# Cross-attention moved ahead of the gated-linear-attention loop, and the pool branch's gate units placed into that loop

## The chip, the cores and the metric

One Trainium2 chip, all 8 cores. Each core handles one element of the batch (4096 x 1024 floats), with no exchange between cores. The metric is the device time of the slowest core, in microseconds.

## The reference

One layer of a streaming encoder: a half-step SwiGLU feed-forward, a token mixer, a second half-step feed-forward and a final norm, each with RMS norms before and after. The mixer, where the change lies, computes from the normed input h:

```python
q, k, v, g_out, f_low, p_in, xq, gates = split(h @ w_in)
# A: per 64-frame chunk: state = decay * state + k^T v ;  o = q @ state
o   = rms_norm(gla_chunked(q, k, v, log_a)) * silu(g_out);   y_a = o @ w_up_gla
# B: trailing means over 2/4/8/16 frames minus the frame, a 128x128 map per group
y_b = multiscale_pool(p_in, w_pool, pool_scale) @ w_up_pool
# C: 4 heads, 256 memory tokens
y_c = memory_cross_attention(xq, rms_norm(mem), w_mem_kv) @ w_up_xattn
gt  = sigmoid(gates)                       # three gates of 1024 channels
merged = gt[0]*y_a + gt[1]*y_b + gt[2]*y_c;  y = merged @ w_o
```

## The kernel before

A core works through its 4096 frames in 8 tiles of 512 frames. In each tile the order is: first feed-forward, mixer, second feed-forward. Every operation is recorded by a helper (`mm` for TensorE at L231, `act` for ScalarE at L208, `tt` and `stt` for VectorE at L215 and L211, `dma` at L205) in one global program order. Each engine then executes its own operations strictly in the order in which they were recorded. Before an operation it waits on semaphores for the operations of other engines that it depends on. So the place in the program sets the order on every engine.

Weights come as slabs of up to 1 MB into a ring of five slots (`load_w`), issued from GpSimd's queue. A slab is issued when the last user of its slot is done. In the first tile weights are read as float32 from the inputs and cast on the way, and SyncE writes the cast slab to a scratch area in HBM; later tiles read that copy. PSUM has eight banks, handed out in rotation by `bank()`.

The mixer of a tile runs in this order: q; the low-rank input of the decay and the pool input; per block of 128 frames the decay, v and k; the output gates (SiLU, `sgT`); the attention queries (`xqT`); the trailing means on VectorE in `plA` and `plB`; four matmuls with `w_pool` and their copies into `mixedT`. Then comes the chunk loop over eight chunks of 64 frames. In turn c, TensorE computes the key-value products of chunk c+1 (`gla_U`), VectorE updates the float32 state of four heads, ScalarE copies each to bf16 (`state16`, one buffer), TensorE multiplies them with q (eight matmuls of 64 columns), and ScalarE copies the output into `oT` (which lies in the space of `uT`, and has that name in the trace). Behind each odd chunk stands one attention head:

```python
if c % 2 == 1:
    xattn_head(c // 2)
```

A head takes two score matmuls, two exponentials on ScalarE (`PT`), two matmuls for the denominator and two for the values, a logarithm and an exponential on ScalarE for the reciprocal, and a product on VectorE.

After the loop the output of the loop is normalised (squares on ScalarE, sums by a matmul with ones, logarithm and exponential) and multiplied with `sgT` into `ogT`, which has the name v_tm in the trace. Then the merge runs over two column groups jg of 512 channels, and in each over the branches in the order pool (1), attention (2), GLA (0). For each of the four 128-channel pieces of a branch, called a unit here, eight matmuls give the gate `bz`, four (pool, attention) or eight (GLA) give the branch's projection `by`, ScalarE computes the sigmoid, and VectorE multiplies, and from the second branch on also adds into `macc`, which lies in `plA`.

Of the kernel before, what the change touches and what calls it, by code (L numbers as in the profile page):

```python
# [7 lines left out]
BF16 = mybir.dt.bfloat16  # L8
AF = mybir.ActivationFunctionType
ALU = mybir.AluOpType  # L10
# [3 lines left out]
T = 512  # L14
# [98 lines left out]
def build_nc(ntiles=NT, stages=("ffn1", "mix", "ffn2", "final")):  # L113
    nc = bass.Bass("TRN2", target_bir_lowering=False)

    def din(name, shape):
        return nc.dram_tensor(name, shape, F32, kind="ExternalInput").ap()
# [7 lines left out]
    w_in = din("w_in", [D, INW])  # L125
# [4 lines left out]
    w_up_gla = din("w_up_gla", [D, D])  # L130
    w_up_pool = din("w_up_pool", [512, D])
    w_up_xattn = din("w_up_xattn", [512, D])
# [13 lines left out]
    with ExitStack() as es:  # L146
        def sb(name, shape, dt):
            return es.enter_context(nc.sbuf_tensor(name, shape, dt))
# [3 lines left out]
        hT = sb("hT", [128, 8, T], BF16)  # L152
# [9 lines left out]
        tmpf = sb("tmpf", [128, 2, T], F32)  # L162
        identf = sb("identf", [128, 128], F32)
        identb = sb("identb", [128, 128], BF16)
        ones_bf = sb("ones_bf", [128, 128], BF16)
# [10 lines left out]
        Vt = sb("Vt", [128, 2, 512], BF16)  # L176
# [5 lines left out]
        ogT = v_flat[:].rearrange("p (j t) -> p j t", j=8)  # L182
        sgT = sb("sgT", [128, 8, T], BF16)
        xqT = sb("xqT", [128, 4, T], BF16)
        pT_ext = sb("pT_ext", [128, 4, 16 + T], F32)
        plA = sb("plA", [128, 4, 16 + T], F32)
        plB = sb("plB", [128, 4, 16 + T], F32)
        mixedT = sb("mixedT", [128, 4, T], BF16)
# [2 lines left out]
        dec = sb("dec", [128, NB, 8], F32)  # L191
        state32 = sb("state32", [128, 4, 256], F32)
        state16 = sb("state16", [128, 1, 4, 256], BF16)
        PT = sb("PT", [128, 2, T], BF16)
        sigt = satmp
        memnT = ogT[:, :, 0:MEM]
        macc = plA[:, :, 0:T]
        mergedT = sgT

        ps = [es.enter_context(nc.psum_tensor(f"ps{i}", [128, 512], F32)) for i in range(8)]  # L200
# [6 lines left out]
        def act(out, in_, func, reads, writes, **kw):  # L207
            S.op("act", lambda h: h.activation(out=out, in_=in_, func=func, **kw), reads, writes)  # L208
# [5 lines left out]
        def tt(out, in0, in1, op, reads, writes):  # L214
            S.op("dve", lambda h: h.tensor_tensor(out=out, in0=in0, in1=in1, op=op), reads, writes)  # L215
# [14 lines left out]
        def mm(out, lhsT, rhs, start, stop, reads, writes):  # L230
            S.op("pe", lambda h: h.matmul(out, lhsT=lhsT, rhs=rhs, start=start, stop=stop), reads, writes)  # L231
# [7 lines left out]
        def bank():  # L239
            for i in range(8):  # L240
                b = (bank_ctr[0] + i) % 8
                if not bank_live[b]:
                    bank_live[b] = True
                    bank_ctr[0] = b + 1
                    return b
            raise AssertionError("no free PSUM bank")

        def rel(*bs):
            for b in bs:
                assert bank_live[b]  # L250
                bank_live[b] = False
# [6 lines left out]
        def load_w(W, k0, nk, c0, ncols):  # L258
            s = slab_ctr[0] % NSLOT
            slab_ctr[0] += 1  # L260
            view = wring[:, s, 0:nk, 0:ncols]
            key = (id(W), k0, nk, c0, ncols)
            if key in scr_index:
                i = scr_index[key]
                src = wscr[i, :, 0:nk * ncols].rearrange("p (k n) -> p k n", k=nk)
                dma("pool", view, src, [("scr", i)], [("w", s)])
                return wring, s
            src = W[k0 * 128:(k0 + nk) * 128, c0:c0 + ncols].rearrange("(k p) n -> p k n", p=128)
            dma("pool", view, src, (), [("w", s)])
            if scr_on[0] and ntiles > 1:  # L270
                i = len(scr_index)
                assert i < NSCR
                scr_index[key] = i
                dst = wscr[i, :, 0:nk * ncols].rearrange("p (k n) -> p k n", k=nk)
                dma("sp", dst, view, [("w", s)], [("scr", i)])
            return wring, s

        UT16 = [("uT", j) for j in range(16)]
        PSK = lambda b: ("ps", b)
        HT_ALL = [("hT", b) for b in range(NB)]  # L280
# [49 lines left out]
        if "mix" in stages:  # L330
# [12 lines left out]
            for hh in range(4):  # L343
                bk = bank()
# [6 lines left out]
            for blk in range(2):  # L351
                bk = bank()
# [109 lines left out]
        def mixer(t):  # L462
            sc = 128.0 ** -0.5
            wr, s = load_w(w_in, 0, 8, 0, 512)
            for hh in range(4):
                bk = bank()
# [6 lines left out]
            bk = bank()  # L473
# [4 lines left out]
            for g in range(4):  # L478
                bk = bank()
# [7 lines left out]
            for b in range(NB):  # L487
                pb = 0
                bk = bank()
# [12 lines left out]
                bk = bank()  # L502
# [18 lines left out]
            for gh in range(2):  # L521
                wr, s = load_w(w_in, 0, 8, 2048 + gh * 512, 512)
                for jj in range(4):
                    bk = bank()
# [6 lines left out]
            for hh in range(4):  # L531
                bk = bank()
# [11 lines left out]
            for g in range(4):  # L544
                src = plA if g in (0, 2) else plB
                w = float(2 ** (g + 1))
# [6 lines left out]
            for g in range(4):  # L553
                bk = bank()
# [2 lines left out]
                rel(bk)  # L557
            vcopy(pT_ext[:, :, 0:16], pT_ext[:, :, T:T + 16], PT_ALL, PT_ALL)

            def xattn_head(hh):  # L560
                pp = hh % 2
                for mc in range(2):
                    bk = bank()
                    mm(ps[bk][:], KT[:, hh, mc * 128:(mc + 1) * 128], xqT[:, hh, :], True, True, ["KT", ("xq", hh)],
                       [PSK(bk)])
                    act(PT[:, mc, :], ps[bk][:], AF.Exp, [PSK(bk)], [("PT", mc)])
                    rel(bk)
                bd = bank()
                for mc in range(2):
                    mm(ps[bd][:], ones_bf[:], PT[:, mc, :], mc == 0, mc == 1, ["ones", ("PT", mc)], [PSK(bd)])  # L570
                bv = bank()
                for mc in range(2):
                    mm(ps[bv][:], Vt[:, mc, hh * 128:(hh + 1) * 128], PT[:, mc, :], mc == 0, mc == 1,
                       ["Vt", ("PT", mc)], [PSK(bv)])
                act(ps[bd][:], ps[bd][:], AF.Ln, [PSK(bd)], [PSK(bd)])
                act(tmpf[:, pp, :], ps[bd][:], AF.Exp, [PSK(bd)], [("tmpf", pp)], scale=-1.0)
                tt(xqT[:, hh, :], ps[bv][:], tmpf[:, pp, :], ALU.mult, [PSK(bv), ("tmpf", pp)], [("xq", hh)])
                rel(bd, bv)

            def gla_U(c):  # L580
                b = c // 2
# [29 lines left out]
            for c in range(8):  # L611
                bus_cur = bus_next
                if c < 7:
                    bus_next = gla_U(c + 1)
                gla_rest(c, bus_cur)
                if c % 2 == 1:
                    xattn_head(c // 2)
            OT_ALL = [("oT", c) for c in range(8)] + UT16
            obanks = []
            for hh in range(4):  # L620
                for e in range(2):
                    act(qT[:, (hh % 2) * 2 + e, :], oT[:, hh * 2 + e, :], AF.Square, OT_ALL, [("qT", (hh % 2) * 2 + e)])
                bk = bank()
# [6 lines left out]
            for hh in range(4):  # L630
                bk = obanks[hh]
# [4 lines left out]
                    tt(ogT[:, he, :], tmpf[:, e, :], sgT[:, he, :], ALU.mult, [("tmpf", e), ("sg", he)],  # L636
                       [("og", he), ("v", he // 2)])
                rel(bk)
            ups = [(w_up_gla, ogT, "og", 8), (w_up_pool, mixedT, "mixed", 4), (w_up_xattn, xqT, "xq", 4)]
            for jg in range(2):  # L640
                for step, i in enumerate((1, 2, 0)):
                    Wu, src, skey, nk = ups[i]
                    wrg, sg_ = load_w(w_in, 0, 8, 4112 + i * 1024 + jg * 512, 512)
                    wru, su = load_w(Wu, 0, nk, jg * 512, 512)
                    for jj in range(4):
                        j = jg * 4 + jj
                        bz = bank()
                        for k in range(8):
                            mm(ps[bz][:], wrg[:, sg_, k, jj * 128:(jj + 1) * 128], hT[:, k, :], k == 0, k == 7,
                               [("w", sg_)] + HT_ALL, [PSK(bz)])  # L650
                        by = bank()
                        for k in range(nk):
                            mm(ps[by][:], wru[:, su, k, jj * 128:(jj + 1) * 128], src[:, k, :], k == 0, k == nk - 1,
                               [("w", su), (skey, k)] + ([("v", k // 2)] if i == 0 else []), [PSK(by)])
                        sp_ = (i * 4 + jj) % 2
                        act(sigt[:, sp_, :], ps[bz][:], AF.Sigmoid, [PSK(bz)], [("sa", sp_)])
                        rel(bz)
                        if step == 0:
                            tt(macc[:, jj, :], sigt[:, sp_, :], ps[by][:], ALU.mult, [("sa", sp_), PSK(by), "plA"],
                               [("macc", jj), "plA"])  # L660
                        else:
                            tt(tmpf[:, sp_, :], sigt[:, sp_, :], ps[by][:], ALU.mult, [("sa", sp_), PSK(by)],
                               [("tmpf", sp_)])
                            if step == 1:
                                tt(macc[:, jj, :], macc[:, jj, :], tmpf[:, sp_, :], ALU.add,
                                   [("macc", jj), ("tmpf", sp_), "plA"], [("macc", jj), "plA"])
                            else:
                                tt(mergedT[:, j, :], macc[:, jj, :], tmpf[:, sp_, :], ALU.add,
                                   [("macc", jj), ("tmpf", sp_), "plA"], [("sg", j)])
                        rel(by)  # L670
            table_prefetch()
            out_and_post(t, w_o, mergedT, "sg", 8, "mix_post_g", 1.0, make_prenorm_tail(t, "ffn2_pre_g"))

# [123 lines left out]
```

How the kernel before makes its waits and increments, by code:

```python
    def run_engine(self, e, h):  # L87
        waited = {}
        for rec in self.ops[e]:
            need = {}
            for (de, di) in rec["deps"]:
                s, v = self.ops[de][di]["tok"]
                if need.get(s, (None, 0))[1] < v:
                    need[s] = (s, v)
            if rec["dma"] and rec["pre"][1] > 0:
                s, v = rec["pre"]
                if need.get(s, (None, 0))[1] < v:
                    need[s] = (s, v)
            for s, (_, v) in need.items():
                if waited.get(s, 0) < v:
                    h.wait_ge(s, v)
                    waited[s] = v
            ins = rec["fn"](h)
            if rec["dma"]:
                ins.then_inc(rec["tok"][0], 16)
            elif rec["marked"]:
                ins.then_inc(rec["tok"][0], 1)
        for k in range(min(self.ndma[e], NDMASEM)):
            n = (self.ndma[e] - 1 - k) // NDMASEM + 1
            h.wait_ge(self.dmasems[e][k], 16 * n)
```

## Time and profile before

| | |
|---|---|
| median of 3 runs (lowest, highest) | 4328.25 us (4240.08, 4479.09) |
| profiled execution | 4254.36 us |
| its span on the slowest core | 4252.8 us |
| spans of the eight cores | 4226.6 to 4252.8 us |
| TensorE matmul busy | 3502.5 us, 82% |
| ScalarE busy | 1316.7 us, 31% |
| VectorE busy | 1254.4 us, 29% |
| mean granted TensorE clock, slowest core | 0.871 |
| one tile (tiles 1 to 6) | about 508 us |

The profile is one execution on the slowest core. Times inside it count from the first instruction. The rows below are from the third tile (its mixer lies near 1354 to 1585 us) and from the first tile. A clock of 1.00 is 2.4 GHz and 0.50 is 1.2 GHz. Ends of matmuls are modelled, so the distance between the starts of two groups tells more than the stated duration of one.

### The profile page before, as it was taken

What the parts mean: (1) busy time and instruction counts of PE and PEld (TensorE: products, weight loads), DVE (VectorE), ACT (ScalarE), POOL (GpSimd) and SP (SyncE); (2) the same over time, 40 slices, a digit from 0 to 9 for tenths busy, and PEclk for the clock granted to TensorE, in tenths of its full rate; (3) what the DMA queues carried; (4) which work ended last, traced back from release to release, by engine and by line L of the source; (5) the groups of instructions that cost most, each with busy time, mean ns of one, the idle gap of its engine ahead of it and who ended that gap; (6) DMA issues with size and microseconds to landing.
All of it is one profiled execution on the core that took longest, in us unless ns stands there. A gap on an engine that the chain in (4) does not pass through costs nothing.

```text
span 4252.8 us, 47891 instructions; the slowest of 8 cores (4226.6 to 4252.8 us)
## 1 busy us (share of the span) xinstructions
PE 3502.5 (82%) x15904; PEld 1584.3 (37%) x15904; DVE 1254.4 (29%) x1925; ACT 1316.7 (31%) x2665; POOL 502.7 (12%) x583
## 2 busy tenths in 40 slices
PE   5787686888888779887789887888888878988778
PEld 2233232343333334343334433344333333434333
DVE  2124212224232332224322243222422234122432
ACT  2134212243222522234222342224322253223522
POOL 1010011101111011110111101110101101111011
PEclk9787788989989789897899878898988979989789
DMA  9997997625466146552466424762437614555245
GB/s 198 223 182 147 217 209 225 215 70 149 130 197 203 50 159 192 165 165 84 146 215 184 144 76 142 227 200 89 130 120 222 198 60 156 169 168 176 84 139 168
DMA packets 264049, 679.55 MB, mean 160 GB/s; under 512 B 13297, under 2 KB 127217, under 8 KB 262786
## 3 DMA queue, kind: packets, MB, share of 16 engines
q0 software_dynamic: 188848, 556.18, 47.1%
q1 hardware_dynamic: 74962, 120.31, 9.6%
q8 instruction: 135, 2.21, 0.2%
q14 instruction: 104, 0.85, 0.1%
HBM read 661.89 MB, written 72.38 MB: 173 GB/s over the span
## 4 chain that ended last, share of the span: by engine, by line
PE 70%; DMA 11%; ACT 8%; DVE 5%; issue 5%; DVEq 0%; ACTq 0%; SPq 0%; POOLq 0%
PE ps L231 70%; DMA wscr<-wring 2%; ACT hbuf L208 2%; ACT hT L208 2%; DVE tmpf L211 2%; DMA xres<-x 1%; DMA wring<-ffn_w_out 1%; DMA y<-xres 1%; DMA wring<-ffn_w_in 1%; ACT ps L208 1%; DVE xres L211 1%; DVE hbuf L211 1%; ACT state L208 1%; DVE state L211 1%; DMA wring<-wscr 1%
## 5 line engine op out<-in xcount | busy, mean ns | idle before, releaser
L231 PE MATMUL ps<-hT,wring 128*128 128x512 bf16 x8512 | 1975.2, 393 | 41.4 <-ACT hT L208 30.6
L231 PEld LDWEIGHTS ps<-hT,wring 128*128 128x128 bf16 x8512 | 854.4, 101 | 1120.8 <-issue 228.4
L205 POOL DMA_DIRECT2D wring<-wscr x518 | 449.6, 868 | 3219.8 <-PE ps L231 3119.0
L208 ACT ACTIVATE satmp<-ps 128x512 f32<-128x512 f32 x544 | 324.9, 597 | 1408.8 <-PE ps L231 1403.0
L231 PE MATMUL ps<-wring,uT 128*128 128x512 bf16 x2816 | 636.1, 389 | 51.7 <-DMA wring<-ffn_w_out 37.6
L215 DVE TENSOR_TENSOR uT<-satmp,ps 128x512 bf16<-128x512 f32 x352 | 242.1, 688 | 1047.0 <-PE ps L231 1011.5
L231 PE MATMUL ps<-identb,hbuf 128*128 128x128 bf16 x784 | 90.8, 291 | 442.0 <-DVE hbuf L211 437.1
L231 PEld LDWEIGHTS ps<-wring,uT 128*128 128x128 bf16 x2816 | 279.8, 100 | 405.5 <-issue 102.2
L208 ACT ACTIVATE hbuf<-ps 128x512 bf16<-128x512 f32 x192 | 112.4, 596 | 432.4 <-PE ps L231 432.4
L231 PEld LDWEIGHTS ps<-identb,hbuf 128*128 128x128 bf16 x784 | 71.0, 130 | 465.7 <-issue 464.0
L208 ACT ACTIVATE hbuf<-xres 128x1024 bf16<-128x1024 f32 x130 | 136.5, 1051 | 180.6 <-DVE xres L211 171.9
L215 DVE TENSOR_TENSOR ssq<-ssp 128x2 f32<-128x2 f32 x48 | 7.7, 161 | 623.9 <-ACT hbuf L208 623.9
L208 ACT ACTIVATE hT<-ps 128x512 bf16<-128x512 f32 x192 | 110.6, 596 | 236.2 <-PE ps L231 224.3
L231 PE MATMUL ps<-wring,hT 128*128 128x512 bf16 x768 | 177.3, 381 | 0.0
L215 DVE TENSOR_TENSOR tmpf<-satmp,ps 128x512 f32<-128x512 f32 x128 | 88.0, 688 | 226.7 <-PE ps L231 220.6
L211 DVE SCALAR_TENSOR_TENSOR tmpf<-ps,rs,gbuf 128x512 f32<-128x512 f32 x192 | 143.3, 747 | 35.7 <-ACT rs L208 35.7
L211 DVE SCALAR_TENSOR_TENSOR xres<-tmpf,xres 128x512 f32<-128x512 f32 x192 | 133.0, 693 | 22.1 <-DVE tmpf L211 0.9
L231 PE MATMUL ps<-v_tm,wring 128*128 128x512 bf16 (+1 forms) x544 | 129.3, 384 | 9.1 <-DMA wring<-w_up_gla 7.8
L231 PE MATMUL ps<-qT,state 128*128 128x64 bf16 x512 | 63.7, 215 | 87.2 <-ACT state L208 77.2
L211 DVE SCALAR_TENSOR_TENSOR hbuf<-xres,rs,gbuf 128x1024 bf16<-128x1024 f32 x98 | 121.5, 1281 | 33.9 <-ACT rs L208 28.8
L211 DVE SCALAR_TENSOR_TENSOR state<-state,dec,ps 128x256 f32<-128x256 f32 x256 | 103.6, 475 | 91.5 <-PE ps L231 86.1
L231 PE MATMUL ps<-wring,sgT 128*128 128x512 bf16 x512 | 116.4, 389 | 14.5 <-DMA wring<-wscr 13.9
(95 smaller groups left out, 2004.0 us busy)
## 6 DMA issues: line engine op xcount, KB each, us to landing
wring<-wscr POOLq DMA_DIRECT2D x395, 1024.0 KB, 8.2
wscr<-wring SPq DMA_DIRECT2D x45, 1024.0 KB, 16.6
wring<-wscr POOLq DMA_DIRECT2D x60, 768.0 KB, 7.8
wring<-wscr POOLq DMA_DIRECT2D x56, 512.0 KB, 5.3
wring<-ffn_w_in POOLq DMA_DIRECT2D x20, 1024.0 KB, 28.0
xres<-x SPq DMA_DIRECT2D x32, 512.0 KB, 9.5
y<-xres SPq DMA_DIRECT2D x32, 512.0 KB, 4.0
wring<-w_in POOLq DMA_DIRECT2D x13, 1024.0 KB, 21.2
```

Source lines behind the costliest of these rows:

```text
L205: S.op(eng, lambda h: h.dma_start(out=out, in_=in_), reads, writes, dma=True)
L208: S.op("act", lambda h: h.activation(out=out, in_=in_, func=func, **kw), reads, writes)
L211: S.op("dve", lambda h: h.scalar_tensor_tensor(out=out, in0=in0, scalar=scalar, in1=in1, op0=op0, op1=op1), reads, writes)
L215: S.op("dve", lambda h: h.tensor_tensor(out=out, in0=in0, in1=in1, op=op), reads, writes)
L231: S.op("pe", lambda h: h.matmul(out, lhsT=lhsT, rhs=rhs, start=start, stop=stop), reads, writes)
```

## The change

The attention head is cut into scores and values, with a second pair of `PT` buffers, and all four heads are recorded ahead of the chunk loop. The body of the merge becomes a function, `merge_unit`. Its eight pool units are recorded in the chunk loop, one behind each chunk: chunks 0 to 3 take the units of jg 0, chunks 4 to 7 those of jg 1. The sums of jg 1 lie in `plB`. What is left behind the normalisation are the attention and GLA branches of both column groups. The number of matmuls, of VectorE operations and of weight slabs stays the same.

```diff
-        PT = sb("PT", [128, 2, T], BF16)
+        PT = sb("PT", [128, 2, 2, T], BF16)
...
+            for hh in range(4):
+                xattn_scores(hh)
+                xattn_pv(hh)
...
+            def merge_slabs(i, jg):
+                Wu, src, skey, nk = ups[i]
+                wrg, sg_ = load_w(w_in, 0, 8, 4112 + i * 1024 + jg * 512, 512)
+                wru, su = load_w(Wu, 0, nk, jg * 512, 512)
+                return (wrg, sg_, wru, su)
+
+            def merge_unit(step, i, jg, jj, slabs):
...
+                mbuf = plA if jg == 0 else plB
+                mk = "plA" if jg == 0 else "plB"
+                macc_j = mbuf[:, jj, 0:T]
+                bz = bank()
+                for k in range(8):
+                    mm(ps[bz][:], wrg[:, sg_, k, jj * 128:(jj + 1) * 128], hT[:, k, :], k == 0, k == 7,
+                       [("w", sg_)] + HT_ALL, [PSK(bz)])
+                by = bank()
+                for k in range(nk):
+                    mm(ps[by][:], wru[:, su, k, jj * 128:(jj + 1) * 128], src[:, k, :], k == 0, k == nk - 1,
+                       [("w", su), (skey, k)] + ([("v", k // 2)] if i == 0 else []), [PSK(by)])
+                sp_ = (i * 4 + jj) % 2
+                act(sigt[:, sp_, :], ps[bz][:], AF.Sigmoid, [PSK(bz)], [("sa", sp_)])
+                rel(bz)
+                if step == 0:
+                    tt(macc_j, sigt[:, sp_, :], ps[by][:], ALU.mult, [("sa", sp_), PSK(by), mk], [("macc", j), mk])
...
                 gla_rest(c, bus_cur)
-                if c % 2 == 1:
-                    xattn_head(c // 2)
+                if c % 4 == 0:
+                    pslabs = merge_slabs(1, c // 4)
+                merge_unit(0, 1, c // 4, c % 4, pslabs)
...
             for jg in range(2):
-                for step, i in enumerate((1, 2, 0)):
-                    Wu, src, skey, nk = ups[i]
-                    wrg, sg_ = load_w(w_in, 0, 8, 4112 + i * 1024 + jg * 512, 512)
-                    wru, su = load_w(Wu, 0, nk, jg * 512, 512)
+                for step, i in ((1, 2), (2, 0)):
+                    slabs = merge_slabs(i, jg)
                     for jj in range(4):
...
+                        merge_unit(step, i, jg, jj, slabs)
```

## Rows read from the trace of the kernel before

**Rows 1.** The page: busy time and share; chain that ended last, by engine.

```profile
PE 3502.5 (82%) x15904; PEld 1584.3 (37%) x15904; DVE 1254.4 (29%) x1925; ACT 1316.7 (31%) x2665; POOL 502.7 (12%) x583
...
PE 70%; DMA 11%; ACT 8%; DVE 5%; issue 5%; DVEq 0%; ACTq 0%; SPq 0%; POOLq 0%
```

**Rows 2.** Third tile: stretch us, busy PE, PEld, DVE, ACT, POOL, clock, DMA share, GB/s.

```profile
1402.80:1423.50 20.70, 20.70 (x97) 9.37 (x96) 10.17 (x11) 7.74 (x12) 4.17 (x5) 1.00 0.63 203
...
1437.60:1447.00 9.40, 6.57 (x30) 2.65 (x30) 3.79 (x10) 6.13 (x15) 0.00 (x0) 0.50 0.00 1
...
1463.50:1475.00 11.50, 4.21 (x9) 1.04 (x10) 7.73 (x12) 8.12 (x15) 0.00 (x0) 0.50 0.00 0
```

**Rows 3.** TensorE in time order: start, us, instructions, [idle before <-releaser], third tile.

```profile
1424.41 0.60 PE L231 MATMUL ps<-v_tm,kt_lo 128*128 128x256 bf16 x4
...
1427.17 1.13 PE L231 MATMUL ps<-qT,state 128*128 128x64 bf16 x8 [1.72 <-ACT state L208]
...
1433.33 1.07 PE L231 MATMUL ps<-PT,ones_bf 128*128 128x512 bf16 x2 [1.83 <-ACT PT L208]
...
1437.60 1.44 PE L231 MATMUL ps<-qT,state 128*128 128x64 bf16 x8 [1.50 <-ACT state L208]
1438.86 1.04 PE L231 MATMUL ps<-v_tm,kt_lo 128*128 128x256 bf16 x4
...
1474.91 3.57 PE L231 MATMUL ps<-hT,wring 128*128 128x512 bf16 x8
1478.31 1.03 PE L231 MATMUL ps<-mixedT,wring 128*128 128x512 bf16 x4
1479.18 1.89 PE L231 MATMUL ps<-hT,wring 128*128 128x512 bf16 x8
...
1481.77 1.89 PE L231 MATMUL ps<-hT,wring 128*128 128x512 bf16 x8
```

**Rows 4.** ScalarE in time order, same stretch.

```profile
1424.31 2.42 ACT L208 ACTIVATE mixedT<-ps,psc_t 128x512 bf16<-128x512 f32 x4
...
1431.29 1.28 ACT L208 ACT_TABLE_LOAD   x1
1432.59 1.08 ACT L208 ACTIVATE PT<-ps 128x512 bf16<-128x512 f32 x2
...
1435.17 0.60 ACT L208 ACTIVATE tmpf<-ps 128x512 f32<-128x512 f32 x1
...
1463.83 1.14 ACT L208 ACTIVATE qT<-uT 128x512 bf16<-128x512 f32 x2
```

**Rows 5.** VectorE in time order, same stretch.

```profile
1424.91 1.66 DVE L211 SCALAR_TENSOR_TENSOR state<-state,dec,ps 128x256 f32<-128x256 f32 x4 [10.98 <-PE ps L231]
1427.20 1.66 DVE L211 SCALAR_TENSOR_TENSOR state<-state,dec,ps 128x256 f32<-128x256 f32 x4 [0.63 <-ACT state L208]
1435.87 0.69 DVE L215 TENSOR_TENSOR xqT<-ps,tmpf 128x512 bf16<-128x512 f32 x1 [7.01 <-ACT tmpf L208]
1436.48 3.21 DVE L211 SCALAR_TENSOR_TENSOR state<-state,dec,ps 128x256 f32<-128x256 f32 x8
```

**Rows 6.** All engines in time order: a pool unit of the merge at full clock.

```profile
1513.11 0.60 ACT L208 ACTIVATE satmp<-ps 128x512 f32<-128x512 f32 x1 [2.86 <-PE ps L231]
...
1513.71 1.89 PE L231 MATMUL ps<-hT,wring 128*128 128x512 bf16 x8
1514.12 0.69 DVE L215 TENSOR_TENSOR plA<-satmp,ps 128x512 f32<-128x512 f32 x1 [1.24 <-PE ps L231]
```

**Rows 7.** GpSimd's queue in time order, third tile: slab loads.

```profile
1486.85 1.77 POOL L205 DMA_DIRECT2D wring<-wscr  x2 [61.64 <-PE ps L231]
```

**Rows 8.** TensorE in time order, first tile: groups that waited longest for weights.

```profile
449.26 3.57 PE L231 MATMUL ps<-v_tm,wring 128*128 128x512 bf16 x8 [7.78 <-DMA wring<-w_up_gla]
...
488.51 9.84 PE L231 MATMUL ps<-wring,sgT 128*128 128x512 bf16 x32 [13.89 <-DMA wring<-wscr]
```

**Rows 9.** First tile, a stretch in the normalisation (columns as in group 2).

```profile
370.00:380.00 10.00, 5.71 (x14) 1.78 (x15) 9.12 (x14) 6.20 (x12) 0.00 (x0) 0.54 0.00 1
```

More of the change, by code:

```diff
@@ L565, in xattn_head, with xattn_pv @@
                        [PSK(bk)])
-                    act(PT[:, mc, :], ps[bk][:], AF.Exp, [PSK(bk)], [("PT", mc)])
+                    act(PT[:, pp, mc, :], ps[bk][:], AF.Exp, [PSK(bk)], [("PT", pp, mc)])
                     rel(bk)
+            def xattn_pv(hh):
+                pp = hh % 2
                 bd = bank()
                 for mc in range(2):
-                    mm(ps[bd][:], ones_bf[:], PT[:, mc, :], mc == 0, mc == 1, ["ones", ("PT", mc)], [PSK(bd)])
+                    mm(ps[bd][:], ones_bf[:], PT[:, pp, mc, :], mc == 0, mc == 1, ["ones", ("PT", pp, mc)], [PSK(bd)])
                 bv = bank()
                 for mc in range(2):
-                    mm(ps[bv][:], Vt[:, mc, hh * 128:(hh + 1) * 128], PT[:, mc, :], mc == 0, mc == 1,
-                       ["Vt", ("PT", mc)], [PSK(bv)])
+                    mm(ps[bv][:], Vt[:, mc, hh * 128:(hh + 1) * 128], PT[:, pp, mc, :], mc == 0, mc == 1,
+                       ["Vt", ("PT", pp, mc)], [PSK(bv)])
                 act(ps[bd][:], ps[bd][:], AF.Ln, [PSK(bd)], [PSK(bd)])
@@ L578, in xattn_head @@
                 rel(bd, bv)
+            for hh in range(4):
+                xattn_scores(hh)
+                xattn_pv(hh)
+            ups = [(w_up_gla, ogT, "og", 8), (w_up_pool, mixedT, "mixed", 4), (w_up_xattn, xqT, "xq", 4)]
+            def merge_slabs(i, jg):
[4 more added lines that the diff above has]
+            def merge_unit(step, i, jg, jj, slabs):
+                Wu, src, skey, nk = ups[i]
+                wrg, sg_, wru, su = slabs
+                j = jg * 4 + jj
+                mbuf = plA if jg == 0 else plB
[14 more added lines that the diff above has]
+                    tt(macc_j, sigt[:, sp_, :], ps[by][:], ALU.mult, [("sa", sp_), PSK(by), mk], [("macc", j), mk])
+                else:
+                    tt(tmpf[:, sp_, :], sigt[:, sp_, :], ps[by][:], ALU.mult, [("sa", sp_), PSK(by)], [("tmpf", sp_)])
+                    if step == 1:
+                        tt(macc_j, macc_j, tmpf[:, sp_, :], ALU.add, [("macc", j), ("tmpf", sp_), mk], [("macc", j), mk])
+                    else:
+                        tt(mergedT[:, j, :], macc_j, tmpf[:, sp_, :], ALU.add, [("macc", j), ("tmpf", sp_), mk],
+                           [("sg", j)])
+                rel(by)
             def gla_U(c):
@@ L638, in mixer @@
                 rel(bk)
-            ups = [(w_up_gla, ogT, "og", 8), (w_up_pool, mixedT, "mixed", 4), (w_up_xattn, xqT, "xq", 4)]
             for jg in range(2):
-                for step, i in enumerate((1, 2, 0)):
-                    Wu, src, skey, nk = ups[i]
-                    wrg, sg_ = load_w(w_in, 0, 8, 4112 + i * 1024 + jg * 512, 512)
-                    wru, su = load_w(Wu, 0, nk, jg * 512, 512)
+                for step, i in ((1, 2), (2, 0)):
+                    slabs = merge_slabs(i, jg)
                     for jj in range(4):
[L646 to L670, printed above, removed]
+                        merge_unit(step, i, jg, jj, slabs)
             table_prefetch()
```

2 lines of the change are left out of this document (1 added, 1 removed).

## The prediction

> **What bounds the kernel now.** I began with the page and then followed one tile in order of time. TensorE is busy for 82% of the span and makes up 70% of the chain that ended last [rows 1]. TensorE sets the time of the whole kernel, but not of the stretch that is changed. The stretches of the third tile's mixer show it [rows 2]. In the 20.7 us before the pool matmuls TensorE is always busy at full clock. In two turns of the chunk loop with an attention head it is busy for 6.57 of 9.40 us, and its granted clock is 0.50. In the normalisation behind the loop it is busy for 4.21 of 11.50 us, at 0.50. The stretch from the first state matmul (1424.41) to the first gate matmul (1474.91) takes 50.5 us [rows 3]. The question is whether eight gate units, 2.59 us each at full clock (1481.77 less 1479.18), disappear into its gaps [rows 3].
>
> The queues of the three engines tell what makes the gaps [rows 3 to 5]. A chunk begins with VectorE's first state update (1436.48). The four bf16 copies follow on ScalarE, the output matmuls start at 1437.60, and TensorE is free of them at 1438.86: 2.38 us. An attention head is a chain of its own: exponentials at 1432.59, denominator matmuls at 1433.33, a logarithm, the reciprocal until 1435.77 (1435.17 + 0.60), then VectorE's product at 1435.87.
>
> **Part 1, attention hoisted.** The same instructions run, now without chunks between the heads. ScalarE gets to them when its four pool copies are done (1424.31 + 2.42 = 1426.73), and the table load for Exp takes 1.28, so the first exponential starts near 1428.0 [rows 4]. The next head's score matmuls stand right behind the last head's value matmuls on TensorE and are done while ScalarE works, so heads follow one another at ScalarE's pace: 1435.77 less 1432.59 = 3.18 us each, 12.7 for four. The second pair of PT buffers shortens nothing, because ScalarE's own order puts logarithm and reciprocal ahead of the next exponentials. After the last reciprocal (1440.7) VectorE's product starts 0.10 later, and the first state update 0.61 behind it (1436.48 less 1435.87) [rows 4, 5]. So the first update comes at about 1441.5, **17.1 us** behind 1424.41. It came at 1424.91 before.
>
> **Part 2, one gate unit per chunk.** This is the part that decides. In program order VectorE now has: four updates of chunk c, the product of unit c, four updates of chunk c+1. The product needs the last matmul of unit c, and unit c stands on TensorE behind the output matmuls of chunk c, which need the updates of chunk c. So everything is in one chain. What is queued behind the waiting product are the next chunk's updates, and for them wait ScalarE's copies and TensorE's next output matmuls. One turn is: 2.38 from first update to free TensorE; the unit's twelve matmuls, 2.59 at full clock; 0.41 until the product starts (1514.12 less 1513.71, when the next matmul issued) [rows 6]; 0.61 until the next update. That is **6.0 us** at full clock. At half clock eight matmuls take 3.40 (1478.31 less 1474.91) in place of 1.73 (two thirds of 2.59) [rows 3], twelve take 5.1, and the turn is 8.5. Only the sigmoid and the output copy are hidden, under the unit's last four matmuls; the one piece of TensorE work that fills the gap is the state matmuls of chunk c+2. A bare turn in the old loop was 2.29 (1427.20 less 1424.91) [rows 5], so a unit adds 3.7 us to it where it cost 2.59 before. The unit is not hidden, and it brings a round trip over VectorE with it.
>
> **The clock in the loop.** No row of before shows this mix. The nearest on the low side is the old loop, which had lost the full clock by its third chunk, with waits of at most 1.83 us before a group of matmuls [rows 2, 3]. On the high side stands any run of matmuls without a gap: behind the normalisation the first eight are slow and the rest are fast. The new loop has 4 us of dense matmuls and then some 2 us with hardly any, so it lies between. I take three slow groups of eight among the eight chunks, the first chunk among them (it follows the attention chain, which ran at 0.50): 3 x 1.7 = 5.1 us. The bounds are one group (1.7) and all eight units slow (8.5 us a turn).
>
> **Part 3, function tables.** Sigmoid in the loop needs its table, the normalisation's logarithm needs the other one back, and the merge needs Sigmoid's again: two loads more in each tile, 1.28 us each, and ScalarE's next instruction started 1.30 after this load's start [rows 4]. The load in the loop is mostly covered by slow matmuls in the first chunk (0.2 us shows; at full clock 0.9). The one before the normalisation is on its chain: 1.3. The last one is where the only one was. The Trainium skill (ScalarE: Activation LUTs, What ACT_TABLE_LOAD costs) gives about 2.66 us for a switch, a drain of about 1.38 us included. By that the estimate for the exposed switch would be 2.7 in place of 1.3 and the whole 4333 us; the rows show no such drain in ScalarE's queue.
>
> **Part 4, weight loads.** The same slabs are loaded in another order. In the third tile the loads queue on GpSimd had nothing to issue for 61.64 us, until the first gate unit released its slots [rows 7]. All five slots are filled in time for the loop in either order, and after the loop the first four slabs needed lie ready. I put this at nothing in tiles 1 to 7. If that cover were gone, a wait like the 7.78 us that tile 0 shows for a slab would stand in each tile [rows 8]. SyncE's queue issues nothing in this stretch but tile 0's copies to scratch, which follow the loads' order.
>
> **The sum for a steady tile.** Before: 50.5 + 8 x 2.59 = 71.2. After: 17.1 (attention) + 7 x 6.0 (seven turns) + 5.1 (clock) + 0.2 + 5.0 (last chunk to the end of its sigmoid: 2.38 + 2.59, since a sigmoid ends, at 1513.11 + 0.60, just when the matmul behind the unit issues [rows 6]; the squares start there) + 11.1 (first square 1463.83 to first gate matmul 1474.91) + 1.3 (table) = 81.8. The slow first gate unit behind the normalisation stands on both sides. That is **+10.6 us** a tile, +74 for tiles 1 to 7.
>
> **Tile 0** is another matter: there the DMA engines are the bound, and TensorE waited 7.78 and 13.89 us for them at the end of the mixer [rows 8], after the transfers had lain idle in the normalisation (share 0.00) [rows 9]. Slots now come free inside the loop, so transfers start again sooner, but only for two slabs at a time, and they pause again until the loop ends, so I expect most of the idle time to be moved and not removed. I take -5 us; the bounds are -20 (most of the two waits, 21.7, goes) and +11 (as any other tile).
>
> **Forecast**: the profiled execution took 4254.4 us (span 4252.8, and 1.6 around it). 4254.4 + 74 - 5 = **4323 us**, 1.6% slower. The median shown is 4328 from 4240, 4328 and 4479, so the profiled execution stands near the fastest; my sum goes from it. Some 2% is what a measurement of this kernel can tell from no change.
>
> **Rivals.**
> - *The clock holds.* Waits inside the new loop are about 1.7 us with dense matmuls between them, and in the third tile it held at full speed through a wait of 1.72 at 1427.17. Against it: it fell behind a 1.83 us wait in the same loop [rows 3]. Then only the first chunk is slow: 3.4 us less in each tile, +7.2, and 4254 + 50 - 5 = 4299. The Trainium skill (TensorE: Matmul & The Clock Gate, Why this matters for your kernels) puts the loss of the clock down to long idle gaps between bursts, which would speak for this case; the fall behind a 1.83 us wait speaks against that rule.
> - *The clock stays low*, as in the old loop's middle (0.50). Turns of 8.5, and a last chunk of 6.7 (2.38 + 3.40 for the gate, the sigmoid, and what lies between): 17.1 + 59.5 + 0.2 + 6.7 + 11.1 + 1.3 = 95.9, +24.7 a tile, 4254 + 173 - 5 = 4422. For it: at half clock a turn's gaps are unchanged. Against it: the first gate unit behind the normalisation had the full clock back after its eight matmuls [rows 3], and a turn has twelve and more in a row.
> - *The units do hide*, the faster side. It takes VectorE's updates of chunk c+1 running while TensorE works on unit c, at the queue of VectorE: then TensorE's own work is the turn, 1.13 (outputs) + 0.43 (state matmuls, four of 256 columns, a sixth of the unit's columns) + 2.59 = 4.1 [rows 3]. The sum is 17.1 + 28.7 + 1.7 + 0.2 + 5.0 + 12.4 = 65.1, -6.1 a tile, 4254 - 43 - 5 = 4206. It decides once a turn is below 5.1 us. Against it stands the queue order, which the old loop shows at work: the updates of 1436.48 waited for the attention product at 1435.87, which had waited 7.01 us [rows 5].
> - *Tile 0 gives more or less* than I take: 4308 to 4339, inside the forecast's own spread.
>
> **Chances**: forecast 0.40, clock holds 0.28, clock low 0.21, units hide 0.06, and 0.05 for something else. Range 4270 to 4425: it takes in the clock cases with tile 0's bounds and leaves out the hidden units. Over 2% slower means above 4339: the low clock and the upper edge of the forecast (more than four slow groups), 0.30. Over 2% faster (below 4169) needs hidden units and more, 0.04. Within 2%: 0.66.
>
> **What the changed profile would show.** Step 1: four heads some 3.2 us apart and the first state update about 17 us behind the first pool matmuls' end. Step 2: first updates of successive chunks 6.0 to 8.5 us apart, and VectorE idle before each unit's product, released by TensorE; an update that starts before the previous unit's product would prove me wrong. The clock: the granted clock in the loop, about 0.85. Tables: two loads more in each tile. In tile 0, the waits for w_up_gla and the scratch copy of w_o shorter.

## The result, and the profile after

The changed kernel takes 4332.11 us in the median of 10 runs, the kernel before 4249.41 in 10: 1.95% slower (ratio 1.0195, 95% interval 1.0182 to 1.0208). Single executions of either kernel in which the cores of one die run at a lower clock are left out of the ratios here. The profiled execution took 4329.49 us.

The page of the changed kernel, the lines that answer to [rows 1]:

```profile
PE 3496.3 (81%) x15904; PEld 1583.4 (37%) x15904; DVE 1253.2 (29%) x1925; ACT 1353.0 (31%) x2681; POOL 502.7 (12%) x583
...
PE 67%; DMA 12%; ACT 9%; DVE 6%; issue 5%; DVEq 0%; ACTq 0%; SPq 0%; POOLq 0%
```

TensorE's busy time is 6.2 us less while the span grew by 75.2 (4328.0 less 4252.8). The time went into waits. In the chain TensorE's share fell from 70% to 67%, and ScalarE, VectorE and the DMA transfers gained a point each. ScalarE has 16 more instructions, the two table loads in each of eight tiles.

The mixer of the third tile, TensorE in order of time, as in [rows 3]:

```profile
1426.80 1.03 PE L231 MATMUL ps<-mixedT,wpool 128*128 128x512 bf16 x4
1427.66 0.59 PE L231 MATMUL ps<-xqT,KT 128*128 128x512 bf16 x2
1432.03 1.07 PE L231 MATMUL ps<-PT,ones_bf 128*128 128x512 bf16 x2 [3.77 <-ACT PT L208]
...
1446.77 1.89 PE L231 MATMUL ps<-hT,wring 128*128 128x512 bf16 x8
1448.49 1.03 PE L231 MATMUL ps<-mixedT,wring 128*128 128x512 bf16 x4
1449.35 0.60 PE L231 MATMUL ps<-v_tm,kt_lo 128*128 128x256 bf16 x4
1452.57 0.56 PE L231 MATMUL ps<-qT,state 128*128 128x64 bf16 x4 [2.62 <-ACT state L208]
...
1475.14 0.22 PE L231 MATMUL ps<-qT,state 128*128 128x64 bf16 x2 [1.53 <-ACT state L208]
...
1476.49 1.89 PE L231 MATMUL ps<-hT,wring 128*128 128x512 bf16 x8
1478.21 1.03 PE L231 MATMUL ps<-mixedT,wring 128*128 128x512 bf16 x4
1479.08 0.60 PE L231 MATMUL ps<-v_tm,kt_lo 128*128 128x256 bf16 x4
1481.13 0.22 PE L231 MATMUL ps<-qT,state 128*128 128x64 bf16 x2 [1.46 <-ACT state L208]
...
1482.38 3.45 PE L231 MATMUL ps<-hT,wring 128*128 128x512 bf16 x8
1485.66 1.03 PE L231 MATMUL ps<-mixedT,wring 128*128 128x512 bf16 x4
...
1488.60 0.22 PE L231 MATMUL ps<-qT,state 128*128 128x64 bf16 x2 [1.47 <-ACT state L208]
...
1511.96 3.62 PE L231 MATMUL ps<-hT,wring 128*128 128x512 bf16 x8
```

Read the starts of the output matmuls (qT,state). From 1475.14 to 1481.13 is a turn of 5.99 us whose unit ran at full clock; from 1481.13 to 1488.60 is one of 7.47 whose first eight matmuls ran slow (3.45 us in place of 1.89). VectorE in the same stretch, as in [rows 5]:

```profile
1450.73 0.69 DVE L215 TENSOR_TENSOR plA<-satmp,ps 128x512 f32<-128x512 f32 x1 [4.74 <-ACT satmp L208]
1451.33 1.65 DVE L211 SCALAR_TENSOR_TENSOR state<-state,dec,ps 128x256 f32<-128x256 f32 x4
1458.23 0.69 DVE L215 TENSOR_TENSOR plA<-satmp,ps 128x512 f32<-128x512 f32 x1 [5.24 <-PE ps L231]
1458.83 1.65 DVE L211 SCALAR_TENSOR_TENSOR state<-state,dec,ps 128x256 f32<-128x256 f32 x4
```

VectorE waits 5.24 us for the unit's last matmul, and only then do the next chunk's updates run. That is the chain which the prediction described. ScalarE's two added table loads, around the first unit and in the normalisation:

```profile
1448.73 1.28 ACT L208 ACT_TABLE_LOAD   x1 [1.18 <-PE ps L231]
...
1499.84 1.14 ACT L208 ACTIVATE qT<-uT 128x512 bf16<-128x512 f32 x2
...
1501.58 1.28 ACT L208 ACT_TABLE_LOAD   x1 [0.60 <-PE ps L231]
```

The stretches: attention, loop, and normalisation (columns as in [rows 2]):

```profile
1427.66:1444.34 16.68, 9.79 (x33) 3.22 (x31) 2.68 (x4) 12.55 (x21) 0.74 (x1) 0.80 0.20 64
1444.34:1500.00 55.66, 38.93 (x184) 17.20 (x184) 17.43 (x40) 23.38 (x50) 1.88 (x3) 0.85 0.10 29
1500.00:1512.00 12.00, 4.05 (x10) 0.95 (x10) 7.67 (x12) 8.91 (x15) 1.55 (x2) 0.61 0.53 177
```

From the pool matmuls' end to the first merge matmul the changed kernel takes 1511.96 less 1427.66 = 84.3 us. The kernel before takes 50.5 there and 20.7 for its eight units later, 71.2 together. So this tile lost 13.1 us in the mixer.

One tile of one core can mislead here, because the slow groups do not fall on the same units everywhere. In the 56 chunk loops of tiles 1 to 7 on all eight cores, 35 have five units whose gate matmuls ran slow, 16 have six and 5 have seven; the mean turn is 7.04 us, and a turn behind the first whose unit ran at full clock takes 6.04.

### The profile page after: what moved, and what is told of

The parts are those of the page before. It is cut to its first block, busy times and chain, and to the rows that moved or that the text cites. A ratio compares the mean times of both kernels' runs of the same rounds, so it can differ in the third digit from the quotient of the medians.

```text
span 4328.0 us, 47643 instructions; the slowest of 8 cores (4303.9 to 4328.0 us)
## 1 busy us (share of the span) xinstructions
PE 3496.3 (81%) x15904; PEld 1583.4 (37%) x15904; DVE 1253.2 (29%) x1925; ACT 1353.0 (31%) x2681; POOL 502.7 (12%) x583
## 4 chain that ended last, share of the span: by engine, by line
PE 67%; DMA 12%; ACT 9%; DVE 6%; issue 5%; DVEq 0%; ACTq 0%; SPq 0%; POOLq 0%
PE ps L231 67%; DMA wscr<-wring 3%; ACT hbuf L208 2%; DVE tmpf L211 2%; ACT hT L208 2%; DMA wring<-ffn_w_out 2%; DMA wring<-ffn_w_in 2%; ACT state L208 1%; DMA xres<-x 1%; DVE state L211 1%; DMA y<-xres 1%; DVE xres L211 1%; ACT ps L208 1%; DVE hbuf L211 1%; DMA wring<-w_in 1%
## 5 line engine op out<-in xcount | busy, mean ns | idle before, releaser
L231 PE MATMUL ps<-hT,wring 128*128 128x512 bf16 x8512 | 2009.4, 398 | 50.3 <-ACT hT L208 31.1
L208 ACT ACTIVATE state<-state 128x256 bf16<-128x256 f32 x256 | 100.8, 416 | 98.3 <-DVE state L211 97.2
```

## The experiments

Each kernel was timed side by side with the kernel before. "Mixer" is, in the second or third tile, the time from the four pool matmuls to the first matmul with w_o: 122.1 us before, 135.65 (1562.45 less 1426.80) in the changed kernel. The table has its mean, and the mean length of a tile from pool matmuls to pool matmuls, over tiles 1 to 7 (1 to 6 for the length) of all eight cores of the profiled execution.

| kernel | mixer, us | tile, us |
|---|---|---|
| before | 122.2 | 505.7 |
| changed | 135.8 | 518.0 |
| hoist_only | 118.9 | 502.4 |
| units_only | 144.5 | 528.0 |
| defer_product | 115.2 | 498.3 |
| exp_gate | 132.3 | 516.3 |
| short_unit | 129.5 | 513.0 |
| fill_gap | 128.5 | 511.6 |
| norm_fill | 111.5 | 494.8 |
| all_filled | 105.2 | 487.5 |
| order_three | 100.5 | 482.8 |
| order_two | 103.7 | 486.5 |

**hoist_only** undoes the units: heads ahead of the loop, all merge units behind it.

```diff
-                if c % 4 == 0:
-                    pslabs = merge_slabs(1, c // 4)
-                merge_unit(0, 1, c // 4, c % 4, pslabs)
...
-                for step, i in ((1, 2), (2, 0)):
+                for step, i in ((0, 1), (1, 2), (2, 0)):
```

> All four heads ahead of the chunk loop, the pool units back in the merge. Theory (the loss is in the loop with units, the hoist itself gains): 16.7 us to the first state update as in the changed kernel, eight turns of 2.29, normalisation 11.1, together 46.1 in place of 50.5 us: about 4 us less in each tile, some 4215 to 4225 us. Rival (the hoist costs, because the heads lose the chunks as cover): 4250 us or more.

Measured: ratio to before 0.993 (0.9904 to 0.9956), runs of 4217 to 4231 us; mixer 118.7. The hoist gains 3.4 us a tile. The loss is not in it.

**units_only** undoes the hoist: heads back behind the odd chunks, each followed by a unit.

```diff
-            for hh in range(4):
-                xattn_scores(hh)
-                xattn_pv(hh)
...
                 gla_rest(c, bus_cur)
+                if c % 2 == 1:
+                    xattn_scores(c // 2)
+                    xattn_pv(c // 2)
```

> One pool unit behind each chunk, the heads left behind the odd chunks. Theory: it loses what the changed kernel loses, and the 4 us a tile of the hoist, and Exp and Sigmoid now alternate, some six table loads more in each tile at 1.28 us: 4327 + 30 + 50 = about 4400 us. Rival (the loss of the changed kernel comes from the hoist): below 4327 us.

Measured: 4422 us in one run (no interval), 137 table loads where the changed kernel has 81, seven more in a tile. Without the hoist the units would have cost more still, 8.7 us a mixer. The edit takes away the hoist's own gain and adds the table loads together, so the run does not tell the two apart.

**defer_product** changes one place in one queue: the product stands in `gla_rest`, behind the next chunk's four updates.

```diff
                 if step == 0:
-                    tt(macc_j, sigt[:, sp_, :], ps[by][:], ALU.mult, [("sa", sp_), PSK(by), mk], [("macc", j), mk])
+                    def product():
+                        tt(macc_j, sigt[:, sp_, :], ps[by][:], ALU.mult, [("sa", sp_), PSK(by), mk],
+                           [("macc", j), mk])
+                        rel(by)
+                    return product
...
                 rel(*bus)
+                if product is not None:
+                    product()
                 bo = bank()
```

> The changed kernel with one difference in order: the product of unit c on VectorE is recorded behind the state updates of chunk c+1. Theory (VectorE's queue makes one chain of unit and chunk): the updates run beside the unit's matmuls, a turn falls from 7.0 to about 4.3 us, some 20 us less in each tile: about 4190 us, below the kernel before. Rival (a turn is long because of the clock and the table loads, not the queue): less than 3 us a tile, above 4305 us.

Measured: ratio to before 0.9806 (0.9732 to 0.9881), runs of 4176 to 4179 us; mixer 115.3 (1511.93 less 1396.65). All engines of this kernel in order of time, one turn (weight loads left out):

```profile
1425.33 0.60 PE L231 MATMUL ps<-v_tm,kt_hi 128*128 128x256 bf16 x4
1425.73 0.69 DVE L215 TENSOR_TENSOR plA<-satmp,ps 128x512 f32<-128x512 f32 x1 [2.06 <-PE ps L231]
1425.88 1.03 PE L231 MATMUL ps<-qT,state 128*128 128x64 bf16 x8
1426.34 1.65 DVE L211 SCALAR_TENSOR_TENSOR state<-state,dec,ps 128x256 f32<-128x256 f32 x4
1426.81 1.89 PE L231 MATMUL ps<-hT,wring 128*128 128x512 bf16 x8
...
1428.53 1.03 PE L231 MATMUL ps<-mixedT,wring 128*128 128x512 bf16 x4
1428.79 0.60 ACT L208 ACTIVATE satmp<-ps 128x512 f32<-128x512 f32 x1 [1.14 <-PE ps L231]
1429.29 1.32 ACT L208 ACTIVATE state<-state 128x256 bf16<-128x256 f32 x4
1429.40 0.60 PE L231 MATMUL ps<-v_tm,kt_lo 128*128 128x256 bf16 x4
...
1429.84 1.13 PE L231 MATMUL ps<-qT,state 128*128 128x64 bf16 x8
```

The updates at 1426.34 run beside the unit's matmuls at 1426.81. The turn is 1429.84 less 1425.88 = 3.96 us, TensorE has no wait in it, and its unit runs at full clock. The mean granted clock of the loops is 0.96, where the changed kernel has 0.84, so the 20.6 us by which the mean mixer is shorter hold both the shorter chain and the clock that comes back with it. The order of one VectorE instruction decides between 1.9% slower and 1.9% faster. The queue is the cause: both kernels have 81 table loads and the same hoist. What moves along with the instruction is only the release of its PSUM bank.

**exp_gate** asks for the price of the table loads (a different function in the pool gates).

```diff
-                act(sigt[:, sp_, :], ps[bz][:], AF.Sigmoid, [PSK(bz)], [("sa", sp_)])
+                act(sigt[:, sp_, :], ps[bz][:], AF.Exp if step == 0 else AF.Sigmoid, [PSK(bz)], [("sa", sp_)])
```

> The changed kernel with Exp in place of Sigmoid in the pool branch's gates (a different function is computed there), so that no function table changes inside the loop or before the normalisation: eight loads a tile where there are ten. Theory (a load costs what the rows show, 1.0 in the first turn and 1.3 before the normalisation): 2.3 us a tile, about 4310 us. Rival (a switch costs a drain as well, 2.66 us each, as the Trainium skill's ScalarE: Activation LUTs, What ACT_TABLE_LOAD costs, has it): 4 to 5 us a tile, about 4290 us.

Measured: ratio to before 1.0147 (1.0069 to 1.0224), runs of 4321 to 4338 us. That interval holds the changed kernel's 1.0195, so the total decides nothing. The profiled execution is the slowest of these, 4338 us. The stages decide, and they have to be taken over all cores, since a slow unit can hide the load in any one tile. From the first square to the first merge matmul it takes 10.7 us in the mean (in the third tile 10.65, 1516.75 to 1527.40) against 12.0 in the changed kernel (12.12, 1499.84 to 1511.96): 1.3 us less, the load alone. No drain of 1.38 us, as the Trainium skill (ScalarE: Activation LUTs, What ACT_TABLE_LOAD costs) has it, shows there. The first turn in the third tile was longer (7.65, from 1461.80 to 1469.45, against 6.99), because its unit ran slow and the changed kernel's did not. Like with like, a first turn whose unit ran at full clock takes 5.95 to 6.00 us here (16 loops) and 6.99 to 7.10 in the changed kernel (8 loops), so 1.0 less; where the gate matmuls took 2.5 to 2.9 us it is 7.6 against 7.8 to 8.2. So the load costs the theory's 1.3 and 1.0, the second only at full clock, and the rival is out. The mixer is 3.5 us shorter, with fewer slow units in it, but a tile only 1.7.

**short_unit** takes four of eight gate matmuls away (a gate from half of h).

```diff
-                for k in range(8):
+                ng = 4 if step == 0 else 8
+                for k in range(ng):
```

> The changed kernel with four of the eight gate matmuls of each pool unit left out (the gate is computed from half of h). Theory (a unit's matmuls lie fully in the turn): four matmuls are 0.86 us at full clock and 1.7 at half, eight times a tile, 7 to 13 us less in each tile: 4225 to 4270 us. Rival (the units are hidden and something else sets the turn): no change, above 4315 us.

Measured: ratio to before 1.0114 (1.0086 to 1.0142), from 4303 us. That is 0.8% less than the changed kernel, some 34 us, where 60 to 100 were expected; the mixer is 6.3 us shorter and a tile 5.0, where 7 to 13 were expected. The rival (no change) is out. The loop's stretch in the third tile of this kernel:

```profile
1443.00:1496.00 53.00, 38.44 (x150) 15.55 (x153) 17.41 (x40) 24.49 (x51) 2.54 (x3) 0.57 0.10 30
```

The granted clock is 0.57 where it was 0.85 in the changed kernel. This is the lowest of the 56 loops: their mean is 0.74 (the changed kernel's 0.84), and the mean turn is 6.45 us against 7.04. The missing matmuls are partly paid back by slower ones. The unit lies in the turn, but its price cannot be read without the clock.

**fill_gap** does the opposite: work added into the waits.

```diff
+                if c > 0:
+                    bf = bank()
+                    for _ in range(6):
+                        mm(ps[bf][:], ones_bf[:], hT[:, 0, :], True, True, ["ones"] + HT_ALL, [PSK(bf)])
+                    rel(bf)
```

> The changed kernel with six extra matmuls of 512 columns on TensorE in turns 1 to 7, just ahead of the output matmuls (their result is not used). They take 1.3 us at full clock and lie in waits of 1.3 to 2.0 us. Theory (some five of eight units run slow because the clock falls in those waits, 1.5 us each): the clock holds after the first chunks, turns fall from 7.0 to about 6.1, 6 us less in each tile, about 4280 us. Rival (the clock in the loop does not hang on the filling of the waits): the extra matmuls only cost, 4327 us or more.

Measured: 4283 and 4294 us in two runs, beside 4253 to 4265 of the kernel before (no interval). Two successive units, TensorE in order of time:

```profile
1466.69 1.89 PE L231 MATMUL ps<-hT,wring 128*128 128x512 bf16 x8
1468.42 1.03 PE L231 MATMUL ps<-mixedT,wring 128*128 128x512 bf16 x4
1469.28 0.60 PE L231 MATMUL ps<-v_tm,kt_lo 128*128 128x256 bf16 x4
1469.72 1.46 PE L231 MATMUL ps<-hT,ones_bf 128*128 128x512 bf16 x6
1471.34 0.22 PE L231 MATMUL ps<-qT,state 128*128 128x64 bf16 x2 [0.17 <-ACT state L208]
...
1472.58 1.89 PE L231 MATMUL ps<-hT,wring 128*128 128x512 bf16 x8
```

Forty-two useless matmuls in each tile make the kernel faster than the changed one: the turn is 5.89 us (1472.58 less 1466.69), at full clock. The first turn stays slow (8.0 in the mean, like the changed kernel's), the other six fall from 6.9 to 6.0, and the loops' clock rises from 0.84 to 0.97. The rival is out. So the loss has two layers: the chain (5.9 where TensorE's work is 4.0), and the clock that falls in the chain's waits (1.1 a turn).

**norm_fill** is defer_product with three attention-branch units in the normalisation's waits. It also records each head's products with `sgT` right behind that head's sums, where they stood behind all four.

```diff
+            xslabs = merge_slabs(2, 0)
             for hh in range(4):
...
                 rel(bk)
+                if hh < 3:
+                    held.append(unit_mm(2, 0, hh, xslabs))
+            for jj in range(3):
+                bz, by = held[jj]
+                unit_sig(2, jj, bz)
+                unit_prod(1, 2, 0, jj, by)
```

> defer_product, and in the normalisation behind the loop, where TensorE waits 2 to 3 us before each pair of matmuls with ones, the matmuls of three attention-branch units are recorded between them; their sigmoids and products follow after the last exponential. Theory (a unit hides where no engine's queue puts it into the chain): 7.8 us of matmuls move into waits, the first merge unit no longer runs slow (1.7), some 2 us come back as a wait for PSUM banks: 7.5 us less in each tile, about 4120 us. Rival (the sums of squares are held up by the units on TensorE): 4160 us or more.

Measured: ratio to before 0.9771 (0.9746 to 0.9796), runs of 4158 to 4167 us; mixer 109.8 in the third tile and 111.5 in the mean, 3.7 less than defer_product. Right in kind, and half of the 7.5 us expected. The end of the normalisation, TensorE alone:

```profile
1460.71 1.89 PE L231 MATMUL ps<-hT,wring 128*128 128x512 bf16 x8
1462.44 1.03 PE L231 MATMUL ps<-xqT,wring 128*128 128x512 bf16 x4
1463.30 0.59 PE L231 MATMUL ps<-qT,ones_bf 128*128 128x512 bf16 x2
1467.79 2.77 PE L231 MATMUL ps<-hT,wring 128*128 128x512 bf16 x8 [3.89 <-ACT satmp L208]
1470.49 1.78 PE L231 MATMUL ps<-xqT,wring 128*128 128x512 bf16 x4
```

The units hide, and a new wait stands behind them: 3.89 us for a ScalarE sigmoid, and the clock falls right behind it (the next unit takes 4.3 us, 1472.11 less 1467.79, in place of 2.6).

**all_filled** adds two more units ahead of the loop's outputs and shifts the rest.

```diff
+            for hh in range(4):
+                xattn_scores(hh)
+                if hh == 0:
+                    held.append(unit_mm(1, 0, 0, pslabs))
+                xattn_pv(hh)
+            unit_sig(1, 0, held[0][0])
...
+            plan = [(0, 1, 0, 2), (0, 1, 0, 3), (0, 1, 1, 0), (0, 1, 1, 1), (0, 1, 1, 2), (0, 1, 1, 3),
+                    (1, 2, 0, 0), (1, 2, 0, 1)]
```

> norm_fill, and one pool unit's matmuls behind the first head's scores, one ahead of the first output matmuls, with the loop's last two turns taken by attention-branch units of the first column group. Two units more lie in waits, 5.2 us, of which some 1 us comes back at the loop's start: 4 us less in each tile than norm_fill, about 4090 us. Rival (ScalarE's extra sigmoids at the start of the loop, or a slab that comes late for the reordered merge, take it back): no faster than norm_fill.

Measured: ratio to before 0.9644 (0.9627 to 0.9661), from 4105 us; mixer 105.1, in the mean 6.3 less than norm_fill where 4 were expected. The rival is out. Its trace has the wait behind the normalisation again (3.90 us) and one of 2.12 us ahead of the first output matmuls, both released by a sigmoid.

**order_three** and **order_two** take these two waits on. The first records matmuls ahead of the sigmoid whose bank they had been given:

```diff
-            unit_sig(1, 0, held[0][0])
...
                     bz1, by1 = unit_mm(1, 0, 1, pslabs)
+                    unit_sig(1, 0, held[0][0])
...
+            late.append((1, 1, x1slabs))
+            held.append(unit_mm(2, 1, 1, x1slabs))
             for (jg, jj, _), (bz, by) in zip(late, held):
```

> all_filled with two changes of order: the matmuls of the unit behind the normalisation are recorded ahead of the first held sigmoid, and those of the unit before the first output matmuls ahead of the first pool sigmoid, so that bank() gives them PSUM banks that are free and not the one that the sigmoid has just let go. Theory (the waits of 3.90 and 2.12 us in front of these units, both released by a ScalarE sigmoid, come from the bank handed out): both waits go, and with the first one the slow groups behind it (1.9 us); about 1.5 us come back as a wait one unit later: 6 us less in each tile, about 4060 us where all_filled took 4105. Rival (ScalarE's and VectorE's backlog after the last exponential is the bound, whatever the bank): no change.

Measured: ratio to before 0.9578 (0.9539 to 0.9617), median 4061.67 us of four runs (4055 to 4069). TensorE behind the normalisation:

```profile
1425.45 0.59 PE L231 MATMUL ps<-qT,ones_bf 128*128 128x512 bf16 x2
1426.83 1.89 PE L231 MATMUL ps<-hT,wring 128*128 128x512 bf16 x8 [0.78 <-DVE tmpf L211]
1429.85 1.02 PE L231 MATMUL ps<-xqT,wring 128*128 128x512 bf16 x4 [1.14 <-DVE tmpf L211]
```

The 3.90 us are now 0.78 and 1.14, and they are released by VectorE's products with the sums of squares, which hold the banks of those sums; the 2.12 us are now 0.26. So the bank handed out was the reason for most of the wait. What is left of it hangs on VectorE's products; nothing was run on that.

order_two holds two units in place of three and records two behind the last pair of sums:

```diff
-                if hh < 3:
+                if 1 <= hh < 3:
...
+            for jj in range(2):
+                late.append((1, jj, x1slabs))
+                held.append(unit_mm(2, 1, jj, x1slabs))
```

> order_three with only two units in the normalisation, behind the second and third pair of sums, and two units recorded behind it ahead of the held sigmoids. Theory: TensorE has 5.2 us of matmuls to do until banks come free and waits for none, but one unit less is hidden (2.6 us): within 1 us a tile of order_three, 4060 to 4070 us. Rival (a wait of some 2 us behind three held units costs the clock): faster than order_three by 2 us a tile, about 4045 us.

Measured: 4079 us in two runs (no interval), mixer 102.8 (983.27 less 880.46) against 100.3 (981.76 less 881.50) in order_three, and 103.7 against 100.5 in the mean. That is 2.5 to 3.3 us a tile slower, about the 2.6 us of the unit that is no longer hidden; the rival is out, and the theory's "within 1 us" was too kind. In the third tile the wait between its first two pairs of sums is 3.41 us, and the eight matmuls behind it ran slow (2.89 us).

order_three is the best version found: 4.2% faster than the kernel before.

## Why the prediction was right or wrong, point by point

**Bound and mechanism: right.** The chain of VectorE's queue was predicted, found, and removed by one change of order. The turn at full clock was put at 6.0 us; it is 5.99 in the rows above and 6.04 in the mean of all such turns. The rival of hidden units was priced at 6.1 us less in each tile than before; defer_product, which lets them hide, has a mixer 7.1 less.

**Attention: right.** Predicted 17.1 us to the first update, measured 16.68. Heads are 2.9 to 3.2 us apart. hoist_only shows a gain of 3.4 us, where the sum implied 4.0 (17.1 and eight turns of 2.29, 35.4 together, against 39.4).

**The clock: right in kind, and the term that failed.** I took three slow groups of eight, 5.1 us. In the third tile it is five of the loop's units (1, 2, 3, 5 and 7, counted from 0), and over all cores and tiles 5 to 7. The seven turns take 49.0 us from first update to first update, 7.1 more than seven of 5.99; 1.0 of it is the table load below, 6.1 the clock. The last unit was slow too, so from its chunk's first update to the squares it was 6.5 and not 5.0. So the term measured 7.6 us and not 5.1. Both rivals on the clock are out: it neither held nor stayed low (0.79 to 0.85 in all 56 loops).

I had also misread where the clock fell in the loop before. Two lines of the kernel before, TensorE and the stretch around it:

```profile
1430.49 1.01 PE L231 MATMUL ps<-xqT,KT 128*128 128x512 bf16 x2
...
1430.40:1431.50 1.10, 1.10 (x4) 0.26 (x4) 0.00 (x0) 0.81 (x2) 0.00 (x0) 0.55 0.00 0
```

This pair takes 0.59 us at full clock (1427.66 above) and 1.01 here. It stands ahead of the wait of 1.83 us, so that wait did not bring the clock down; the waits ahead of the fall were 1.72 and 0.71. What held against "the clock holds" was sound, its reason was not: waits shorter than those of the new loop had already come before a fall.

**Tables: one of two sizes right.** In the normalisation the load costs 1.3 us against exp_gate as taken (0.9 against the kernel before), and not the 2.66 that the Trainium skill (ScalarE: Activation LUTs, What ACT_TABLE_LOAD costs) gives for a switch. In the first turn I took 0.2, since I expected its unit to be slow. In the third tile it ran at full clock, and the turn was 6.99 us, 1.0 above 5.99. In 48 of the 56 loops the unit was slow as I had expected, and there the load shows 0.2 to 0.6 us against exp_gate. In the third tile the clock's 2.5 us more and the first turn's 0.8 more (1.0 less 0.2), with 0.8 less in attention and normalisation together, make 84.3 against 81.8: +13.1 a tile in place of +10.6.

**Weight loads: right.** No matmul of the mixer in tiles 1 to 7 waited for a slab, on any core.

**Tile 0: its waits moved as described, its size is not shown.** Predicted -5 us. The two waits that TensorE still has for weights there:

```profile
465.98 6.48 PE L231 MATMUL ps<-wring,sgT 128*128 128x512 bf16 x16 [5.58 <-DMA wring<-w_o]
483.63 9.64 PE L231 MATMUL ps<-wring,sgT 128*128 128x512 bf16 x32 [11.18 <-DMA wring<-wscr]
```

The wait of 7.78 us for w_up_gla is gone, on all eight cores; the one for w_o grew from 0.61 to 5.58, and the one for the scratch copy fell from 13.89 to 11.18. From the first tile's pool matmuls to the second's it took 592.12 us before and 588.00 after, 4.1 less. But cores of one kernel lie between 579 and 593 us there, and their mean falls by only 0.6. The bounds (-20 to +11) hold, and -5 cannot be told from nothing.

**The sum.** Seven tiles at +13.1 would be +92; from the second tile's pool matmuls to the end it was +85 (75.2 + 9.8, since they came 9.8 us earlier, 908.21 in place of 917.97). In the means of the table the mixer grew by 13.6 us and the tile by 12.3, so the rest of a tile took 1.3 less. Why is open: nothing here isolates it.

**The number itself.** 4323 us was built from the profiled execution, 4254.4, as +1.6%; measured 4332.1 and +1.95%, inside the range. In microseconds the forecast is +69 and the measurement +83 (4332.1 less 4249.4). The steps that fell short are those above: the clock at 5.1 us a tile where it took 7.6, and the table load in the loop at 0.2 where it took 1.0 in the third tile. Tile 0's -5 is not borne out either. A second step failed in how the number was set out. Beside the 4328 us shown as median of three, 4323 reads as no change; of those three runs two were far above the level of the profiled one, and the median of ten is 4249.4. The profiled execution was the right base, and the forecast should have been put as a ratio to it. And the line that some 2% is what a measurement can tell from no change was wrong: the interval is 1.0182 to 1.0208, so a loss of 1.95% is told from none.

## What to carry to other kernels

To fill one engine's gaps with work from elsewhere, follow the filler through every queue, to its last instruction. Here the filler's TensorE part was in the right place and its VectorE tail stood in front of the instructions that the gap was waiting for; moving the tail one step later turned 1.9% slower into 1.9% faster. After that, look at who owns the PSUM bank that the next matmul gets. Three held units keep six of the eight banks, so an allocator that takes the next free one in program order hands out the bank just let go, with its last reader still to run.

## What the runs showed of the hardware that I had not expected

Useless matmuls can pay: 42 in each tile raised the granted clock of the loop from 0.84 to 0.97 and cut its turns, behind the first, from 6.9 to 6.0 us. Leaving half of the gate matmuls out lowered it to 0.74, and the kernel got faster by only 0.8%.

A table load cost what its row shows, 1.3 us before the normalisation, and 1.0 in a first turn at full clock; beside slow matmuls 0.2 to 0.6 of it showed.

A saving need not reach the end of a tile whole. Exp_gate's mixer was 3.5 us shorter in the mean and its tile 1.7. The runs do not show what takes the rest back.
